# One transformer layer on eight cores: separate gathers for the two halves of an expert, another order of the w_ada loads, and smaller first ids

## The diff under test

- The places aside of w_ada grow from two to four and take units 3 to 6 and 11 and 12. Only unit 0 is issued ahead of x; units 1 to 7 come right behind x, with no wait for the ring. The second group's query and key weights wait until seven units are multiplied. The small loads of GpSimd's queue (mask, heads, lambdas and others) wait for x. The product of the bias table and its copies move behind the first transposes, and the forget logits around the first query product.
- Units 20 to 23 (the output gate) are loaded after y's last product, into four of the gather slots, and multiplied on VectorE behind the selection of the first pair. Gather 7, the first into one of these slots, waits for them.
- The expert table is read as rows of 4 KB. A pick has two gathers, u by 2 x id and v by 2 x id + 1, with semaphores of their own; v of a pick is issued four picks behind u. A u half is gathered anew once its dot product is taken, a v half once TensorE has used it.
- The first eight ids of the first pair are chosen from 8x8 sums of the eight best keys of either side, before the second eight keys are found.
- Some semaphores are shared between loads that lie far apart.

```diff
-ASIDE = [11, 12]
-ADA_UNITS = 24
+ASIDE = {3: 0, 4: 1, 5: 2, 6: 3, 11: 0, 12: 1, 20: 0, 21: 1, 22: 2, 23: 3}
+ADA_UNITS, LATE = 24, 20
+V_BEHIND = 4
+LATE_SLOT = UV_SLOTS - 4
 ADA1 = 8
...
+def aside_turn(a):
+
+    return sum(ASIDE[b] == ASIDE[a] for b in ASIDE if b <= a)
...
              (88 * KB, "pt_diff_hi", [P, TT, T // 2], F32R), (92 * KB, "pt_diff_lo", [P, TT, T // 2], F32R)],
-            [(64 * KB, "a_aside", [P, 2, 2 * D], F32)],
...
         def ada_place(a):
-            return a_aside[:, ASIDE.index(a), :] if a in ASIDE else a_raw[:, ring_index(a) % A_SLOTS, :]
+            if a >= LATE:
+                return uv_rows[:, LATE_SLOT + ASIDE[a], :]
+            return a_aside[:, ASIDE[a], :] if a in ASIDE else a_raw[:, ring_index(a) % A_SLOTS, :]
 
         def ada_loaded(a):
-            return aside_loaded[ASIDE.index(a)] if a in ASIDE else a_loaded[ring_index(a) % A_SLOTS]
+            return aside_loaded[ASIDE[a]] if a in ASIDE else a_loaded[ring_index(a) % A_SLOTS]
 
...
-            for a in range(A_SLOTS):
-                load_ada(a)
+            load_ada(0)
             for kb in range(TT):
                 sp.dma_start(xr[:, kb, :], x_in[:, kb, :]).then_inc(x_loaded[kb], 16)
-            for a in range(A_SLOTS, ADA1):
+            for a in range(1, ADA1):
                 load_ada(a)
-            for g in range(2):
-                load_q(g)
-                load_k(g)
+            load_q(0)
+            load_k(0)
+            sp.wait_ge(ada_step, 2 * 7)
+            load_q(1)
+            load_k(1)
             for a in range(8, 11):
                 load_ada(a)
             sp.wait_ge(q_rows_mm, 2)
-            for a in ASIDE:
+            for a in range(11, 13):
                 load_ada(a)
             sp.wait_ge(qw_mm, KD)
             sp.dma_start(wv_diff[:, :, :], w_v[0]).then_inc(wv_loaded[0], 16)
...
-                load_ada(a)
+            load_ada(19)
             sp.wait_ge(turned, PASSES)
             sp.dma_start(keys_sb[:, :, :], keys).then_inc(keys_loaded, 16)
             sp.wait_ge(g_mm, KD // 2 + KD)
             for j in range(1, 3):
                 sp.dma_start(w_pq_sb[j][:, :, :, :], w_pq[j]).then_inc(pq_loaded[j], 16)
-            sp.wait_ge(ada_step, 2 * ADA_UNITS)
+            sp.wait_ge(ada_step, 2 * LATE)
             sp.dma_start(w_pq_sb[3][:, :, :, :], w_pq[3]).then_inc(pq_loaded[3], 16)
+            sp.wait_ge(y_mm, 1)
+            for a in range(LATE, ADA_UNITS):
+                load_ada(a)
...
-            pool.dma_start(heads_raw[:, :, :], heads_in).then_inc(mask_loaded, 16)
-            pool.dma_start(mask_raw[:, :], mask_in).then_inc(mask_loaded, 16)
...
+            pool.wait_ge(x_loaded[TT - 1], 16)
+            pool.dma_start(heads_raw[:, :, :], heads_in).then_inc(mask_loaded, 16)
...
-            def gather(n):
+            def gather(n, ready, ids_of, used, part, loaded):
 
                 if n < TOPK and n % EARLY == 0:
-                    pool.wait_ge(ids_ready, n // EARLY + 1)
+                    pool.wait_ge(ready, n // EARLY + 1)
                 elif n % TOPK == 0:
-                    pool.wait_ge(ids_ready, n // TOPK + TOPK // EARLY)
+                    pool.wait_ge(ready, n // TOPK + TOPK // EARLY)
+                if n == LATE_SLOT:
+                    pool.wait_ge(ada_step, 2 * ADA_UNITS)
                 if n >= UV_SLOTS:
-                    pool.wait_ge(v_used, n - UV_SLOTS + 1)
-                pool.indirect_dma_start(uv_rows[:, n % UV_SLOTS, :], None, peer_uv,
-                                        bass.IndirectOffsetOnAxis(ap=ids[:, n:n + 1], axis=0)).then_inc(uv_loaded[n % UV_SLOTS], 16)
-
-            for n in range(PICKS):
-                gather(n)
+                    pool.wait_ge(used, n - UV_SLOTS + 1)
+                pool.indirect_dma_start(uv_rows[:, n % UV_SLOTS, part * D:(part + 1) * D], None, peer_uv.rearrange("e (h d) -> (e h) d", h=2),
+                                        bass.IndirectOffsetOnAxis(ap=ids_of[:, n:n + 1], axis=0)).then_inc(loaded[n % UV_SLOTS], 16)
+
+            for n in range(PICKS + V_BEHIND):
+                if n < PICKS:
+                    gather(n, ids_ready, ids, u_used, 0, u_loaded)
+                if n >= V_BEHIND:
+                    gather(n - V_BEHIND, ids_v_ready, ids_v, v_used, 1, v_loaded)
...
 
             act.wait_ge(gain_ready, 1)
+            for k in range(4):
+                keys_high(2 * k)
+                first_mods(k)
+                keys_high(2 * k + 1)
+            first_mods(4)
             act.wait_ge(bias_mm, 1)
             act.activation(bias_hi[:, :], ps[:, 6, :], ACT.Copy).then_inc(bias_hi_done, 1)
-            for k in range(3):
-                keys_high(k)
+            for k in range(5, KD):
                 first_mods(k)
-            keys_high(3)
-            for k in range(3, KD - 1):
...
-            act.wait_ge(ada_step, 2 * ADA_UNITS)
+            act.wait_ge(ada_step, 2 * LATE)
...
-            ada_tiles(2 * A_SLOTS)
+            ada_tiles(2)
...
-            dve.wait_ge(bias_hi_done, 1)
-            V.tensor_tensor(bias_lo[:, :], ps[:, 6, :], bias_hi[:, :].bitcast(F32), ALU.subtract).then_inc(bias_lo_done, 1)
             for k in range(4):
                 ada_tiles(2)
                 xt_low(2 * k)
                 xt_low(2 * k + 1)
-                if k == 1:
-                    forget_weights(0)
+            forget_weights(0)
+            ada_tiles(2)
+            dve.wait_ge(bias_hi_done, 1)
+            V.tensor_tensor(bias_lo[:, :], ps[:, 6, :], bias_hi[:, :].bitcast(F32), ALU.subtract).then_inc(bias_lo_done, 1)
+            ada_tiles(4)
+            forget_weights(1)
             dve.wait_ge(lam_loaded, 16)
...
-            ada_tiles(2)
-            forget_weights(1)
...
             V.scalar_tensor_tensor(o_t[:, 0:N_DIFF, :].rearrange("p u t -> p (u t)"), o_raw[:, :, :].rearrange("p u t -> p (u t)"),
                                    gsub[:, :], o_rstd[:, :], ALU.mult, ALU.mult).then_inc(diff_ready, 1)
-            ada_tiles(8)
-            mod_out(5)
-
...
+            def first_ids():
+
+                s = lambda p: ps[:, 4, p * P:(p + 1) * P]
+                few = cand_left[:, 0:4, :].rearrange("p a b -> p (a b)")
+                dve.wait_ge(key_scores, 1)
+                for p in range(2):
+                    steps.count(V.max(top_v[:, p, 0:8], s(p)))
+                steps.wait()
+                apart()
+                for p in range(2):
+                    steps.count(V.max_index(top_i[:, p, 0:8], top_v[:, p, 0:8], s(p)))
+                square = [P, 8, 8]
+                steps.after(V.tensor_tensor(few.rearrange("p (a b) -> p a b", b=8), top_v[:, 0, 0:8].unsqueeze(2).to_broadcast(square),
+                                            top_v[:, 1, 0:8].unsqueeze(1).to_broadcast(square), ALU.add))
+                steps.after(V.max(best[:, 0:8], few))
+                apart()
+                steps.count(V.tensor_scalar(top_f[:, :, 0:8], top_i[:, :, 0:8], 2.0, None, ALU.mult))
+                steps.after(V.max_index(pos[:, 0, 0:8], best[:, 0:8], few))
+                decode(0, 0, EARLY, 8)
 
...
-                if j == 0:
-
-                    steps.wait()
-                    decode(j, 0, EARLY)
...
+                four = [P, 2, b - a, side]
+                found, key = (match[:, i].rearrange("p (h k) a -> p h k a", h=2)[:, :, a:b, 0:side] for i in range(2))
                 steps.after(V.tensor_tensor(found, pos_f[:, :, a:b].unsqueeze(3).to_broadcast(four),
-                                            iota[:, :].unsqueeze(1).unsqueeze(1).to_broadcast(four), ALU.is_equal))
-                dve.wait_ge(level1_done, j + 1)
-                steps.after(V.tensor_tensor(key, found, top_f[:, :, :].unsqueeze(2).to_broadcast(four), ALU.mult))
+                                            iota[:, 0:side].unsqueeze(1).unsqueeze(1).to_broadcast(four), ALU.is_equal))
+                if side == TOPK:
+                    dve.wait_ge(level1_done, j + 1)
+                steps.after(V.tensor_tensor(key, found, top_f[:, :, 0:side].unsqueeze(2).to_broadcast(four), ALU.mult))
...
+                dve.wait_ge(ids_ready, j + 2 if side == TOPK else 1)
+                V.tensor_scalar(ids_v[:, j * TOPK + a:j * TOPK + b], ids[:, j * TOPK + a:j * TOPK + b], 1, None, ALU.bitwise_or).then_inc(ids_v_ready, 1)
...
-                    dve.wait_ge(uv_loaded[slot], 16 * (n // UV_SLOTS + 1))
+                    dve.wait_ge(u_loaded[slot], 16 * (n // UV_SLOTS + 1))
...
+            first_ids()
             choose(0)
+            ada_tiles(2 * (ADA_UNITS - LATE))
+            mod_out(5)
...
-                    pe.wait_ge(uv_loaded[slot], 16 * (n // UV_SLOTS + 1))
+                    pe.wait_ge(v_loaded[slot], 16 * (n // UV_SLOTS + 1))
...
```

(72 more changed lines are left out.)

66 lines of the change are left out of this document (30 added, 36 removed).

## The program it belongs to

```python
mod = silu(c) @ w_ada + b_ada                      # 1024 x 6144, 24 units of 1 MB in the kernel
sh1, sc1, gt1, sh2, sc2, gt2 = split(mod, 6)
h = rmsnorm(x, g_pre_mix) * (1 + sc1) + sh1
y = hybrid_mixer(h, ...)                           # differential and forgetting attention, @ w_o
x = x + gt1 * rmsnorm(y, g_post_mix)
h = rmsnorm(x, g_pre_ffn) * (1 + sc2) + sh2
# peer_ffn(h): 8 heads, two sets of 128 keys, 16384 experts
q = (h @ w_pq).reshape(T, 8, 2, 128)
s = einsum('thpd,pnd->thpn', q, sub_keys)
sv, si = top_k(s, 16)
top_s, top_pos = top_k(sv[..., 0, :, None] + sv[..., 1, None, :], 16)
ids = (si[..., 0, :, None] * 128 + si[..., 1, None, :])[top_pos]
w = softmax(top_s) * gelu(einsum('chkd,cd->chk', peer_u[ids], h))
y = einsum('chk,chkd->cd', w, peer_v[ids])
x = x + gt2 * rmsnorm(y, g_post_ffn)
```

## Where the time went without the edit

| what | value |
|---|---|
| time, median of 3 | 405.19 us (404.98 to 405.89) |
| the profiled execution, its own time | 405.7 us |
| its span on core 4, the slowest | 403.9 us |
| spans of the 8 cores | 387.5 to 403.9 us |
| busy: PE / DVE / ACT / POOL | 256.6 / 235.5 / 93.0 / 75.9 us |
| moved by DMA | 121.26 MB, mean 300 GB/s |
| a tile of w_ada on VectorE (line 673), a unit has two | 1221 ns |
| y's last products end (line 1158) | 163.65 us |
| first gather issued (line 428) | 191.78 us |

### One profiled run, no edit

How to read it: one execution, slowest core, us unless ns; L and a number is a source line. 1 busy time by engine, 2 the same in 40 slices (tenths; PEclk the granted TensorE clock), 3 DMA queues, 4 the chain that set the end, 5 groups by cost and what they waited for, 6 DMA issues and landing times.

```text
span 403.9 us, 4713 instructions; the slowest of 8 cores (387.5 to 403.9 us)
## 1 busy us (share of the span) xinstructions
PE 256.6 (64%) x1812; PEld 154.3 (38%) x1812; DVE 235.5 (58%) x554; ACT 93.0 (23%) x198; POOL 75.9 (19%) x104
## 2 busy tenths in 40 slices
PE   3068389998999999497705765356333466434654
PEld 1047238698998986136501331012110011100111
DVE  1607945688987427528443984596445964454463
ACT  3145517527344432012400300110001100000002
POOL 5540000000000000000723043232402323223000
PEclk9998799999999999889877686665956856686866
DMA  6996999999909999990799999999999999999980
GB/s 162 343 248 248 281 280 342 386 309 327 383 23 280 317 335 330 326 391 15 228 317 329 338 343 344 338 350 341 338 318 339 328 344 341 339 340 345 336 361 26
DMA packets 18390, 121.26 MB, mean 300 GB/s; under 512 B 2062, under 2 KB 2318, under 8 KB 5312
## 3 DMA queue, kind: packets, MB, share of 16 engines
q0 software_dynamic: 9616, 67.80, 49.4%
q1 hardware_dynamic: 8672, 53.03, 39.5%
q10 hardware_dynamic: 80, 0.13, 0.1%
HBM read 120.70 MB, written 0.26 MB: 299 GB/s over the span
## 4 chain that ended last, share of the span: by engine, by line
DMA 51%; PE 24%; DVE 16%; issue 2%; ACT 2%; POOL 2%; SPq 1%; DVEq 0%; POOLq 0%
DMA uv_rows<-in_peer_uv,ids 36%; DMA a_raw<-in_w_ada 9%; DMA xr<-in_x_in 6%; DVE a_raw L673 5%; PE ps L1305 5%; PE ps L1077 4%; DVE uv_rows L973 3%; PE ps L1219 3%; PE ps L1012 3%; PE ps L1014 3%; PE ps L1013 3%; PE ps L1058 2%; POOL uv_rows L428 2%; DVE xt_lo L683 1%; DVE diag L985 1%
## 5 line engine op out<-in xcount | busy, mean ns | idle before, releaser
L1305 PE MATMUL ps<-uv_rows,diag 128*64 128x512 f32 x256 | 92.9, 891 | 98.5 <-DVE diag L985 98.5
L973 DVE CUSTOM_DVE_ANT_0 uv_rows<-uv_rows,ps 128x1024 f32<-128x1024 f32 x64 | 77.4, 1220 | 80.3 <-DMA uv_rows<-in_peer_uv,ids 80.2
L428 POOL DMA_INDIRECT uv_rows<-in_peer_uv,ids x64 | 60.7, 948 | 291.8 <-DVE ids L955 173.0
L1305 PEld LDWEIGHTS ps<-uv_rows,diag 128*64 128x64 f32 x256 | 24.6, 201 | 164.5 <-DVE diag L985 114.9
L673 DVE CUSTOM_DVE_ANT_0 a_raw<-a_raw,silu_row 128x1024 f32<-128x1024 f32 x44 | 51.9, 1221 | 21.8 <-DMA a_raw<-in_w_ada 17.0
L626 ACT ACTIVATE act_sb<-dots 128x4 f32<-128x4 f32 (+2 forms) x19 | 3.9, 205 | 169.9 <-DVE dots L973 169.9
L1012 PE MATMUL ps<-xt_hi,qw_hi 128*128 128x512 f32 (+3 forms) x64 | 20.7, 323 | 0.0
L1013 PE MATMUL ps<-xt_lo,qw_hi 128*128 128x512 f32 (+3 forms) x64 | 20.5, 320 | 0.0
L1014 PE MATMUL ps<-xt_hi,qw_lo 128*128 128x512 f32 (+3 forms) x64 | 20.5, 320 | 0.0
L767 DVE SCALAR_TENSOR_TENSOR qw_lo<-ps,mod,qw_hi 128x512 fp32r<-128x512 f32 x16 | 12.0, 751 | 7.5 <-ACT qw_hi L507 5.6
L1042 PE MATMUL ps<-table_r,relb_rows 97*128 97x512 f32 x16 | 6.8, 609 | 12.4 <-POOL table_r L410 12.4
(11 more groups left out here) (265 smaller groups left out, 421.5 us busy)
## 6 DMA issues: line engine op xcount, KB each, us to landing
a_raw<-in_w_ada SPq DMA_DIRECT2D x22, 1024.0 KB, 15.8
w_pq<-in_w_pq SPq DMA_DIRECT2D x4, 2048.0 KB, 18.2
wo_sb<-in_w_o SPq DMA_DIRECT2D x4, 1024.0 KB, 14.5
xr<-in_x_in SPq DMA_DIRECT2D x4, 512.0 KB, 19.2
wq_diff<-in_w_q SPq DMA_DIRECT2D x2, 1024.0 KB, 11.6
wk_diff<-in_w_k SPq DMA_DIRECT2D x2, 1024.0 KB, 19.3
wq_fox<-in_w_q SPq DMA_DIRECT2D x2, 1024.0 KB, 19.7
wk_fox<-in_w_k SPq DMA_DIRECT2D x2, 1024.0 KB, 22.0
```

Of the source, the lines that this page charges most:

```text
L428: pool.indirect_dma_start(uv_rows[:, n % UV_SLOTS, :], None, peer_uv, bass.IndirectOffsetOnAxis(ap=ids[:, n:n + 1], axis=0)).then_inc(uv_l ...
L973: V.tensor_tensor_reduce(uv_rows[:, slot, 0:D], uv_rows[:, slot, 0:D], ps[:, 5:7, :].rearrange("p a n -> p (a n)"), 1.0, 0.0, ALU.mult, AL ...
L1305: done = mm(ps[half * OWN:(half + 1) * OWN, 0, :], diag[:, g % DIAGS, e, :], uv_rows[:, slot, D + half * HALF:D + (half + 1) * HALF], star ...
```

## Forecast, written ahead of the run

The kernel was taken as bounded by its transfers, with holes. Gains of 8.5 + 6 + 2 us at the first gather and 1.5 at the tail, less 3 in the hole, made 15: 390 us, range 382 to 399.

## Measured

Slower: a run takes 1.5% more time than it did.

| | median | range |
|---|---|---|
| before | 405.43 us | 404.98 to 405.89 |
| after | 410.99 us | 410.50 to 413.05 |

The ratio of after to before is 1.0147 with a 95% interval of 1.0109 to 1.0184: slower by about 6 us, where 390 us had been forecast. All ratios leave out slow executions, in which one die or the whole kernel is disturbed; only the kernel with two gathers of 64 partitions had no others. The profiled execution of after took 410.5 us; its slowest core, core 1, spans 408.6 us, against 403.9 us on core 4 before.

A forecast was written before the change was run, and what follows sets the result against it.

The forecast's parts named there:

- The front: Start of the kernel: x lands near 16 us, VectorE's eight units set the pace, first key product 8.5 us earlier.
- The work around y: Before the query: last four units go behind y, ending TensorE's wait for VectorE; 5 us, perhaps 1 more from the clock.
- The first ids chosen from 8x8 sums: Selection before the first gather: the 8x8 ids leave out about 2 us.
- the first gather: Start of the gathers: comes near 175.5 us instead of 191.8 us.
- The late 4 MB: Loads of the last four w_ada units: keep the queues busy up to the first gather.
- the pace of the gathers: From the first gather to the last landing: 64 MB took about 201.5 us; that pace is kept.
- Rows of 4 KB move more slowly: Strongest way to end slower: 3.5 us a pick instead of 3.1, gathers 25 us more, near 415 us; slower 0.08.
- A hole of 3 us: Eighth pick: waits until all 24 units are multiplied, while ten half gathers hold 15 us of transfers; 3 us lost.
- The tail: End of the kernel: with v landing last, falls by 1 to 2 us, booked as 1.5.

## Looking back

### Why the prediction was wrong

The main cause of the measured outcome is the split of each pick's gather into two of 4 KB rows with v four picks behind. With whole rows put back and all else kept as changed, the ratio to before is 0.9758; with the split it is 1.0147. So the split costs 4.0% (1.0147 / 0.9758), about 16 us, and turns a gain of about 10 us into a loss of 6 us. Put alone on the kernel before, it costs 3.3%, 13 us.

Point by point:

- The front was to bring the first key product 8.5 us earlier, by x landing near 16 us instead of 28.9 us and VectorE setting the pace behind it. x was in at 18.4 us. The key product came at 55.86 us instead of 61.52 us, 5.7 us earlier: the term was too large by 3 us. The products of the query, which come just ahead of it, did start 8.7 us earlier (47.02 us, 55.68 us before), when VectorE's eighth unit and the query weights were both in at 46.9 us. The 3 us were lost behind that: these 16 products took 5.37 us at a granted clock of 0.68 instead of 3.61 us at 1.00, after TensorE had waited 4.25 us for the weights. And the eight products of the forget logits, which stood ahead of them before, now stood between them and the key product (52.39 to 54.37 us).
- The work around y was to give 5 us, by the late units no longer standing ahead of it, and 1 us by the clock. It gave 5.2 us and 3.1 us: the idle 5.07 us ahead of the products behind y was gone, and between there and the first key scores TensorE's granted clock was 1.00, not 0.78, so that twelve products took 2.80 us and not 4.84 us. With the late units put back ahead of y the changed kernel took 2.1% more, but on the die without the waits told of below only about 0.3%.
- The first ids chosen from 8x8 sums were to give 2 us: from the first key scores to the first gather it is now 5.2 us, was 8.1 us, a gain of 2.9 us.
- So the first gather was forecast near 175.5 us, from 191.8 us, and came at 174.5 us on the slowest core. On this pair of cores the sum up to there held, by terms that were off in both directions, which is partly luck. In the mean of the eight cores the first gather came 12.6 us earlier (186.4 to 173.8 us), not 16.
- The first failing step: that sum was booked as a gain of the whole kernel. It counted the late 4 MB, the last four units of w_ada, as something that fills the queues up to the first gather and costs nothing behind it. The gathers are bound by the transfers, so every byte that is still out when they start is paid behind them: 70.5 MB moved from the first gather to the end, 67.5 MB before. 3.0 MB at 324 GB/s are 9 us, by estimate. The kernel with whole rows shows it without the split: its first gather comes 12 us earlier in the mean of the cores, its stage from there to the end is 8 us longer (218.6 against 210.2 us), of which 3.1 MB at 333 GB/s are 9 us. Between the kernels with the split the difference is smaller: on the die without the waits told of below the stage took 224.1 us with the split alone and 227.6 us with the late units as well. Why it is not 9 us there stays open.
- The second failing step, which with what came along is the larger: the pace of the gathers was kept at that of the 8 KB rows. It fell from 338 to 324 GB/s on a busy queue, which over 67.1 MB is 8.6 us (207.1 against 198.5). With whole rows put back it was 333 to 335 GB/s, so about 6 of the 8.6 us go with the split; where the rest comes from is not shown. "Rows of 4 KB move more slowly" had been named as the way to lose, at 3.5 us a pick; measured were 1.049 MB / 324 GB/s = 3.24 us, 3.10 us before.
- On top came the dip to 285 and 188 GB/s between 220 and 240 us on core 1, about 5 us of transfers, and a slower drain at the end. The dip follows waits of TensorE and VectorE that the profile ascribes to nothing. They were on the four cores of one die in all five kernels with 4 KB rows, once die 0 and four times die 1, 22 to 87 us on TensorE of a core, against 0 to 7 us with one gather of whole rows; with two gathers of 64 partitions they were 2 to 17 us, again on one die only. The stage of that die was longer than the other's by 3.5 to 7 us in four of the five. Holding the queues short did not remove them. What makes them stays open.
- A hole of 3 us had been forecast at the eighth pick, whose slot is taken by the last units until VectorE has multiplied them. It did not appear: GpSimd waited 4.0 us for them, but the queues held enough: in any 10 us between 177 and 197 us they were 0.98 to 1.01 busy, at 307 to 326 GB/s.
- The tail, from the last landing to the end, was to fall by 1 to 2 us. It fell from 9.5 to 7.1 us. That was no gain, since the transfers thinned out before it. In steps of 2 us, the queues of before moved 406 to 434 GB/s from 384 to 392 us and then 86; those of core 4 of after fell over 320, 295 and 205 to 111 GB/s between 382 and 390 us.

On core 1 against core 4 before this adds up, as an estimate, as -17.2 us at the first gather, +9 us for the other loads, +8.6 us for the pace, +5 us for the dip: +5 us, and the spans differ by 4.7 us.

The split has two parts of about the same size. With v issued right behind u, and both waiting until the slot is used, the ratio is 0.9955: 2.0% above whole rows, 1.9% below the changed kernel. In the first part lies most of the pace, 327 to 329 instead of 333 to 335 GB/s. With the second, the lag and the earlier release of the u halves, the pace fell to 323 to 326 GB/s, which is some 2 us of its 8. It also brought another rhythm of TensorE: it waited 55 times for a single v instead of 17 times for a group's weights, and its granted clock in the steady part was 0.50 to 0.57 instead of 0.67 to 0.74. That this rhythm costs the rest is likely but not shown. Whether the shorter rows or the number of gathers costs the first part could not be told: two gathers of 64 partitions with 8 KB rows moved only 225 to 235 GB/s. The Trainium skill (DMA: Bandwidth & Descriptors, Rules for kernel authors) asks for 128 partitions and at least 1 MiB per DMA. The half gathers of 0.5 MB at 324 to 327 against 333 to 338 GB/s agree in direction, but no run separates size from number.

### What to carry to other kernels

When a stage is bound by transfers, an earlier start is worth only what the queues have already moved: count the bytes still out at the new start, and add them to the stage. Splitting a gather to free one half earlier can pay only if slots bound the stage; here the queues were already 0.99 busy, so nothing could be won there, and smaller rows, twice the gathers and the lag between the halves took 4%. A change made of several parts is best measured in parts: here the order of the loads, the late units and the 8x8 ids win 2.4% together (1.9 to 2.9%), and the split that came with them hides it.

### What was not expected of the hardware

- Gathers into 64 partitions of half the size moved 225 to 235 GB/s with the DMA share at 1.01 to 1.02, against 333 to 335 GB/s for gathers over all 128 partitions. The Trainium skill (SBUF — State Buffer, Can I just issue two DMAs to hit both halves?) says that two transfers are not fused, and that only one over all 128 partitions reaches all 16 ports. The trace agrees as to the pace and does not show the ports: 225 GB/s is 0.68 of 333 GB/s, though the gathers for the two halves were issued one right behind the other.
- GpSimd needs 956 ns for a gather of 0.5 MB in 128 rows of 4 KB and 948 ns for one of 1 MB in 128 rows of 8 KB, and 898 to 910 ns for one of 0.5 MB in 64 rows: its cost goes by the gather and hardly by the bytes.
- Engines that wait for nothing in the program can crawl, one instruction in 0.7 to 2.9 us, on all four cores of one die and on none of the other. VectorE's selection took 24 us there (302.5 to 326.8) and 9 us in the kernel before (224.3 to 233.4).
- A queue that is 0.99 to 1.00 busy moved 324, 327, 333 or 338 GB/s in four kernels: the share of busy time alone does not show the pace.
